# Weight halves of a dense layer kept in device memory after their first split, and fetched into a ring of three buffers

## The edit

A weight tile is split only at its first use, which lies in the first block for all but the last `w_down` generation. After that split both halves are stored to `w_split` in device memory (1 MB each), and every later use fetches the two halves, 2 MB, ready made. Each side has a ring of three 1 MB buffers in which plain, high and low tiles take the next place in turn, seen under two types (`twice`). A fetch into a place waits for what was there: for the split if it was plain, for TensorE, and for the store after a first use, if it was a half. In a later use the high half is fetched one generation ahead and the low half once TensorE is done with the generation before. The split of a first use also waits until the halves before it on its side are stored. TensorE now waits for the high half at the start of a generation and for the low half before the third pass; the passes of `w_out` and `w_down` are reordered so that the low half comes third. The code of the d side mirrors that of the u side and is left out; so are the up and down matmuls, whose waits change like those of `w_out`.

```diff
+    def twice(self, name, shape):
+        with self.nc.sbuf_tensor(f"{self.tag}_{name}_raw", shape, F32) as plain:
+            pass
+        return plain, self.sb(name, shape, F32R)
...
+class Weights:
+
+
+    def __init__(self, side, seen):
+        self.gens = weight_gens(side)
+        self.first, self.slot, self.count, self.over, self.splits = [], {}, {}, {}, [0]
+        held, loads = [], [0, 0, 0]
+        for i, gen in enumerate(self.gens):
+            first = gen not in seen and (gen[0] != "out" or on_u("out", gen[1]) == (side == "u"))
+            if first:
+                seen[gen] = side, i
+            self.first.append(first)
+            self.splits.append(self.splits[-1] + first)
+            for part in ("raw", "hi", "lo") if first else ("hi", "lo"):
+                n = len(held)
+                self.slot[i, part] = n % 3
+                self.over[i, part] = held[n - 3] if n >= 3 else None
+                held.append((i, part))
+                if part == "raw" or not first:
+                    loads[n % 3] += 1
+                    self.count[i, part] = 16 * loads[n % 3]
...
-        ur = m.sb("ur", [P, KC, FG])
-        uh = m.sb("uh", [P, KC, FG], F32R)
-        ul = m.sb("ul", [P, KC, FG], F32R)
-        dr = m.sb("dr", [P, FC, D])
-        dh = m.sb("dh", [P, FC, D], F32R)
-        dl = m.sb("dl", [P, FC, D], F32R)
+        ru, wu = m.twice("wu", [P, 3, KC * FG])
+        rd, wd = m.twice("wd", [P, 3, KC * FG])
...
+            def piece(gen, half):
+                kind, g = gen
+                return w_split[{"out": 0, "up": OG, "down": OG + NFG}[kind] + g, :, half]
+
+            def plain(gen):
+                kind, g = gen
+                if kind == "down":
+                    return w_down[g * FG:(g + 1) * FG, :].rearrange("(f p) n -> p f n", p=P)
+                return (w_out if kind == "out" else w_up)[:, g * FG:(g + 1) * FG].rearrange("(c p) n -> p c n", p=P)
+
+            def stored(gen):
+                side, i = first_use[gen]
+                if side == "u":
+                    sp.wait_ge(s_us, 32 * wts_u.splits[i + 1])
+                else:
+                    sp.wait_ge(s_ds, 32 * wts_d.splits[i + 1])
...
             def up_loads():
-                i = 0
-                for b in range(MB + 1):
-                    groups = [] if b == MB else [("out", g) for g in range(OG) if on_u("out", g, b)]
-                    groups += [("down", NFG - 1)] if b else []
-                    groups += [] if b == MB else [("up", g) for g in range(1, NFG)]
-                    for kind, g in groups:
-                        yield -80e3 if i == 0 else gen_start(plan.u_end, i - 1)
-                        if i:
-                            sp.wait_ge(s_ul, 2 * i)
-                        if kind == "down":
-                            sp.dma_start(ur2, w_down[g * FG:, :].rearrange("(c p) n -> p c n", p=P)).then_inc(s_ur, 16)
+                def vacated(i, part):
+                    if wts_u.over[i, part]:
+                        q, what = wts_u.over[i, part]
+                        if what == "raw":
+                            sp.wait_ge(s_ul, 2 * wts_u.splits[q + 1])
                         else:
-                            src = (w_out if kind == "out" else w_up)[:, g * FG:(g + 1) * FG]
-                            sp.dma_start(ur[:], src.rearrange("(c p) n -> p c n", p=P)).then_inc(s_ur, 16)
-                        i += 1
+                            sp.wait_ge(s_full, plan.u_end[q])
+                            if wts_u.first[q]:
+                                sp.wait_ge(s_us, 32 * wts_u.splits[q + 1])
+
+                for i, gen in enumerate(wts_u.gens):
+                    yield -80e3 if i == 0 else gen_start(plan.u_end, i - 1)
+                    if wts_u.first[i]:
+                        vacated(i, "raw")
+                        at = wts_u.slot[i, "raw"]
+                        sp.dma_start((raw_f if gen[0] == "down" else raw_k)[0][at], plain(gen)).then_inc(s_u[at], 16)
+                    else:
+                        stored(gen)
+                        vacated(i, "hi")
+                        at = wts_u.slot[i, "hi"]
+                        sp.dma_start(raw(wu[:, at]), piece(gen, 0)).then_inc(s_u[at], 16)
+                    if i and wts_u.first[i - 1]:
+                        sp.wait_ge(s_ul, 2 * wts_u.splits[i])
+                        for half, part in enumerate(("hi", "lo")):
+                            sp.dma_start(piece(wts_u.gens[i - 1], half), raw(wu[:, wts_u.slot[i - 1, part]])).then_inc(s_us, 16)
+                    if not wts_u.first[i]:
+                        yield gen_start(plan.u_end, i)
+                        vacated(i, "lo")
+                        at = wts_u.slot[i, "lo"]
+                        sp.dma_start(raw(wu[:, at]), piece(gen, 1)).then_inc(s_u[at], 16)
...
+            def high_ready(side, i):
+                if side == "u" and wts_u.first[i]:
+                    pe.wait_ge(s_uh, 2 * wts_u.splits[i + 1])
+                elif side == "u":
+                    pe.wait_ge(s_u[wts_u.slot[i, "hi"]], wts_u.count[i, "hi"])
...
-                if j == 0 and on_u("out", gg, b):
-                    pe.wait_ge(s_ul, 2 * (up_gen("out", b, gg) + 1))
-                elif j == 0:
-                    pe.wait_ge(s_dl, 2 * (down_gen("out", b, gg) + 1))
-                hi, lo = (uh, ul) if on_u("out", gg, b) else (dh8, dl8)
+                side, i = ("u", up_gen("out", b, gg)) if on_u("out", gg, b) else ("d", down_gen("out", b, gg))
+                if j == 0:
+                    high_ready(side, i)
+                hi, lo = halves(side, i, by_k)
                 n = 0
-                for q, (xx, ww) in enumerate(((xh, hi), (xh, lo), (xl, hi))):
+                for q, (xx, ww) in enumerate(((xh, hi), (xl, hi), (xh, lo))):
                     for c in range(KC):
                         if n:
                             yield plan.start[k] + n * T_256
+                        if j == 0 and q == 2 and c == 0:
+                            low_ready(side, i)
...
             def up_splits():
                 for i in range(MB * UGENS):
+                    if not wts_u.first[i]:
+                        continue
                     yield gen_start(plan.u_end, i)
-                    act.wait_ge(s_ur, 16 * (i + 1))
+                    at, to = wts_u.slot[i, "raw"], wts_u.slot[i, "hi"]
+                    act.wait_ge(s_u[at], wts_u.count[i, "raw"])
                     if i:
                         act.wait_ge(s_full, plan.u_end[i - 1])
-                        act.wait_ge(s_ul, 2 * i)
+                        act.wait_ge(s_ul, 2 * wts_u.splits[i])
+                        if wts_u.first[i - 1]:
+                            act.wait_ge(s_us, 32 * wts_u.splits[i])
                     for k in range(2):
-                        c = slice(4 * k, 4 * k + 4)
-                        act.activation(uh[:, c], ur[:, c], ACT.Copy).then_inc(s_uh, 1)
+                        c = slice(1024 * k, 1024 * k + 1024)
+                        act.activation(wu[:, to, c], ru[:, at, c], ACT.Copy).then_inc(s_uh, 1)
...
             def up_rests():
                 for i in range(MB * UGENS):
+                    if not wts_u.first[i]:
+                        continue
+                    at, hi, lo = [wts_u.slot[i, part] for part in ("raw", "hi", "lo")]
                     for k in range(2):
                         yield gen_start(plan.u_end, i)
-                        c = slice(4 * k, 4 * k + 4)
-                        pool.wait_ge(s_uh, 2 * i + k + 1)
-                        pool.tensor_tensor(ul[:, c], ur[:, c], raw(uh[:, c]), ALU.subtract).then_inc(s_ul, 1)
+                        c = slice(1024 * k, 1024 * k + 1024)
+                        pool.wait_ge(s_uh, 2 * wts_u.splits[i] + k + 1)
+                        pool.tensor_tensor(wu[:, lo, c], ru[:, at, c], raw(wu[:, hi, c]), ALU.subtract).then_inc(s_ul, 1)
...
+    w_split = scratch("w_split", OG + 2 * NFG, P, 2, KC * FG)
```

More of the change, by code:

```diff
@@ L1247, in up_banks, with weight_gens @@
     return [(f, i) for i in cuts for f in range(FC)] if g == 0 else [(f, i) for f in range(FC) for i in cuts]
+def weight_gens(side):
+    gens = []
+    for b in range(MB + 1):
+        if side == "u":
+            gens += [] if b == MB else [("out", g) for g in range(OG) if on_u("out", g, b)]
+            gens += [("down", NFG - 1)] if b else []
+            gens += [] if b == MB else [("up", g) for g in range(1, NFG)]
+        elif b < MB:
+            gens += [("out", g) for g in range(OG) if not on_u("out", g, b)]
+            gens += [("up", 0)] + [("down", g) for g in range(NFG - 1)]
+    return gens
+class Weights:
[17 more added lines that the diff above has]
+                    self.count[i, part] = 16 * loads[n % 3]
 CHAIN = 3000.0
@@ L1327, in weave, with phase_stream @@
     streams.to(plan.total + 1e9)
-def phase_stream(nc, qT, kT, vS, ident, diag_mask, mix, x, w_out, norm_g, w_up, w_down, y):
```

(135 more changed lines are left out.)

## What the kernel has to compute

```python
proj = rmsnorm(x, norm1_g) @ w_in                  # front phase: gated linear attention, and q, k, v
o_sb = sb_prompt(sq, sk, sv)                       # stick-breaking attention, 8 heads of 64, blocks of 128 queries
mix  = concatenate([og, o_sb])                     # og: gated linear attention, 512 wide; o_sb: 512 wide
h = x + mix @ w_out                                # 1024 x 1024
u = rmsnorm(h, norm2_g) @ w_up                     # 1024 x 4096
y = h + square(relu(u)) @ w_down                   # 4096 x 1024
```

## The kernel as it stood

| | before |
|---|---|
| time, median of 3 runs | 3195.88 us |
| time of the profiled execution | 3199.01 us |
| its span in the profile | 3197.2 us |
| busy TensorE matmul, VectorE, ScalarE, GpSimd | 3002.1, 1930.0, 1858.6, 1106.6 us |
| mean granted TensorE clock | 0.973 of full speed |
| high halves on ScalarE (`st_dh`, half of the generations) | 180 pieces, 180.7 us, 1051 ns each |
| low halves on GpSimd (`st_ul` and `st_dl`) | 360 pieces, 860.5 us, about 2.41 us each |
| weight fetches `st_ur`, `st_dr` | 1024 KB each, 5.0 to 5.2 us from issue to landing |
| read from and written to device memory | 355.03 and 68.55 MB |
| first matmul on a low half of the u side in the first block | starts at 911.9 us |
| first matmul on the first block's last `w_down` low half | starts at 1265.7 us |

### One profiled run, no edit

The page is one execution under the profiler, slowest core; times in us unless marked ns, Lnnn a source line. Parts: engine busy times, 40 slices in busy tenths (PEclk is TensorE's granted clock), DMA queues, the critical chain, the costliest instruction groups (busy, mean ns, idle before and its releaser), DMA issues. The chain is left out here.

```text
span 3197.2 us, 47143 instructions
## 1 busy us (share of the span) xinstructions
PE 3002.1 (94%) x17166; PEld 2547.9 (80%) x17166; DVE 1930.0 (60%) x3481; ACT 1858.6 (58%) x3441; POOL 1106.6 (35%) x642
## 2 busy tenths in 40 slices
PE   8999999999679989999999998998999999999999
PEld 6877788777578878877888877777788888779998
DVE  3655646557457756666675776777757677653333
ACT  4444434443468876766665777677657666653443
POOL 0321514114236663333333322222232333234665
PEclk9999999999779999999999999999999999999999
DMA  6664746544545543333333332232233433333443
GB/s 197 181 192 152 216 135 178 166 130 114 189 137 193 178 161 124 113 115 106 109 106 107 109 117 92 93 98 83 97 126 129 139 119 108 105 117 119 132 140 114
DMA packets 316071, 426.65 MB, mean 133 GB/s; under 512 B 18289, under 2 KB 227202, under 8 KB 314818
## 3 DMA queue, kind: packets, MB, share of 16 engines
q1 hardware_dynamic: 315842, 423.64, 41.9%
HBM read 355.03 MB, written 68.55 MB: 132 GB/s over the span
## 5 line engine op out<-in xcount | busy, mean ns | idle before, releaser
L2010 POOL TENSOR_TENSOR st_ul<-st_ur,st_uh 128x1024 fp32r<-128x1024 f32 x180 | 430.2, 2412 | 823.5 <-ACT st_uh L1797 823.5
L2017 POOL TENSOR_TENSOR st_dl<-st_dr,st_dh 128x1024 fp32r<-128x1024 f32 x180 | 430.3, 2413 | 612.0 <-ACT st_dh L1807 612.0
L1981 DVE TENSOR_TENSOR st_ya<-st_ya,st_dp 128x512 f32<-128x512 f32 x544 | 365.0, 681 | 108.4 <-PE st_dp L1697 106.3
L1891 DVE TENSOR_TENSOR_SCAN st_g<-st_z,st_g,st_a 128x511 f32<-128x511 f32 (+2 forms) x336 | 369.8, 1100 | 0.8 <-issue 0.2
L1968 DVE TENSOR_TENSOR st_tl<-st_dp,st_th 128x512 fp32r<-128x512 f32 (+2 forms) x168 | 96.8, 576 | 436.9 <-ACT st_dp L1845 436.8
L536 PE MATMUL fr_pj<-fr_wl,fr_xh 128*128 128x512 f32 x816 | 332.5, 408 | 0.0
L1697 PE MATMUL st_dp<-st_dh,st_tl 128*128 128x512 f32 x1020 | 331.3, 399 | 0.0
L1697 PE MATMUL st_dp<-st_dh,st_th 128*128 128x512 f32 x1020 | 330.7, 399 | 0.0
L536 PE MATMUL fr_pj<-fr_wh,fr_xh 128*128 128x512 f32 x816 | 326.0, 400 | 4.2 <-DVE fr_xl L846 4.2
L1697 PE MATMUL st_dp<-st_dl,st_th 128*128 128x512 f32 x1020 | 329.7, 398 | 0.0
L536 PE MATMUL fr_pj<-fr_wh,fr_xl 128*128 128x512 f32 x816 | 323.6, 397 | 0.0
(11 more groups left out here) (174 smaller groups left out, 6213.6 us busy)
## 6 DMA issues: line engine op xcount, KB each, us to landing
st_ur<-in_w_up SPq DMA_DIRECT2D x75, 1024.0 KB, 5.2
st_dr<-in_w_down SPq DMA_DIRECT2D x75, 1024.0 KB, 5.0
fr_wr<-in_w_in SPq DMA_DIRECT2D x96, 512.0 KB, 4.6
st_v<-v_split SPq DMA_DIRECT2D x72, 256.0 KB, 5.4
v_split<-fr_vs SPq DMA_DIRECT2D x21, 512.0 KB, 3.8
st_ur<-in_w_out SPq DMA_DIRECT2D x10, 1024.0 KB, 5.1
st_dr<-in_w_out SPq DMA_DIRECT2D x10, 1024.0 KB, 5.2
fr_xb<-in_x SPq DMA_DIRECT2D x17, 512.0 KB, 4.7
```

What stands on the lines that cost most here:

```text
L1891: ins = dve.tensor_tensor_scan(g[:, u % 2, n - 2::-1], z[:, u % 2, n - 1:0:-1], a[:, u % 2, n - 2::-1], g[:, u % 2, n - 1:n], ALU.add, ALU ...
L1981: dve.tensor_tensor(part, part, dp[:, k % BANKS], ALU.add).then_inc(s_fd, 1)
L2010: pool.tensor_tensor(ul[:, c], ur[:, c], raw(uh[:, c]), ALU.subtract).then_inc(s_ul, 1)
L2017: pool.tensor_tensor(dl[:, k], dr[:, k], raw(dh[:, k]), ALU.subtract).then_inc(s_dl, 1)
```

## Timing with the edit

New time over old: 0.9882, so faster.

The changed kernel took 3158.91 us (median of 4 runs, 3155.45 to 3162.54) beside 3196.64 us for the kernel before (4 runs): a ratio of 0.9882 with a 95% interval of 0.9865 to 0.9899, 38 us or 1.2% faster. The profiled execution after the change took 3157.03 us, its span is 3155.2 us.

A forecast was written before the change was run, and what follows sets the result against it. TensorE was taken to bound the kernel once attention runs beside the dense layers. From 3196 us, 45 won in later blocks and 25 lost in the first gave 3176; it predicted 3172 us, 8 times in 10 between 3125 and 3225.

The forecast's parts named there:

- The gain: Later blocks: removing the splits wins half of TensorE's 91.5 us of waits for attention's `st_wl`, about 45 us.
- ScalarE's 2.01 us and GpSimd's 4.74 us per generation: Weight splits: one generation holds these engines so long, feeding the `st_wl` waits; about 300 and 690 us of work go.
- The fetches of 2 MB stay hidden: Later blocks: 2 MB fetched per generation instead of 1 adds some 70 GB/s to 102 to 109, below about 317.
- The loss: First block: 105 MB plus about 15 MB other traffic at 317 GB/s takes 379 us against 354, 25 us lost.
- The way to slower: First block: 4 MB stores per generation pair, about 6 us over 17 pairs, 100 us lost, 3250 us; slower given 0.22.

## Looking back

### Why the prediction was right, with both its terms less than half of what was measured

**Main cause.** The kernel became 38 us faster because the weight splits after the first block are gone: with both left out of later generations and nothing else of the change made, the stretch from the first block's end to the last block's `w_out` (the middle stretch below) took 1558.6 us against 1659.4 before, and the changed kernel takes 1559.8 there. The stores in the first block, 423 us long instead of 364, took 59 of the 100 us back.

**Direction and time.** Forecast: 3172 us, 24 us faster, from 45 us won in the later blocks and 25 lost in the first; that sum gives 3176, and the forecast does not say where its last 4 us come from. Measured: 3158.91 us, 38 us faster. Parts of the profiled spans: front +1, first block +59, middle stretch -100, last stretch -3, in all, before rounding, -42. The forecast named the right causes in both places. Its two terms were each less than half of the measured ones; that the time came so near is in part luck, since the 34 us missed in the loss made up for 34 of the 55 missed in the gain.

**The gain, "half the 91.5 us" that TensorE waited for attention's `st_wl`, "about 45", was 100.** Of the 91.5 us only 62.4 lay in the middle stretch, and there they fell to 6.5: 56 us, nearly all of them and not half. Three things were left out. TensorE's other waits in that stretch, most of them for a tile of attention's output (9.9 us before, none after), gave 16 us more; its idle time of every kind fell from 83.3 to 11.6 us. The granted clock rose: by stretches of 20 us, its shortfall from full speed, summed over their length, was 22.8 us before and 1.8 us after (1.00 is full speed, 2.4 GHz; a lower value is a mean with time at 1.2 GHz). The lowest stretches before, at 0.83, began at 1725, 1985 and 2405 us and held 2.0, 3.6 and 4.3 us of idle time; one at 2165 us with 3.3 us stayed at 1.00, so what decides it is not shown. 72 and 21 us are 93 of the 100; the last 7 are not traced.

**Two engines, not one.** The forecast named ScalarE's 2.01 us and GpSimd's 4.74 us per generation, the latter beside a VectorE operation that took 2.22 us instead of 0.16, and did not say which counts. In kernels that left out one of them in later generations, GpSimd's halves alone gave 71 us of the middle stretch and ScalarE's alone 70, where leaving out both gave 101: the two don't add. Attention's chain passes both engines, and TensorE's waits for it fell from 60.7 us (1270 to 2850 us) to 20.2 and 19.1 us with either split gone, to 6.6 us with both. A slack in the chain that hides one hold-up but not two would read like this; that slack was not measured by itself. That GpSimd holds up VectorE by reading SBUF beside it is what the Trainium skill, in "SBUF — State Buffer" under "Who interferes with whom", says of a VectorE instruction with two SBUF inputs. The traces agree: 704 ns on average for the 128x1 operation with two SBUF inputs in the kernel before, 160 without GpSimd's pieces, while the 128x1 operation with one input in PSUM took 155 ns in both.

**The fetches of 2 MB stay hidden: right.** From 1500 to 2500 us the DMA share rose from between 0.32 and 0.34 to 0.52, at 183 to 186 GB/s, and the middle stretch was as short as in the kernel that fetches 1 MB and splits nothing there.

**The loss, "25 us", by 120 MB at 317 GB/s, was 59.** Two errors in this term worked against each other. The bytes were too few: the first block moved 131 MB (310 GB/s times 422.8 us), which at the forecast's 317 GB/s are 413 us, 59 more than its 354. So with the right bytes the sum would have met the measured loss, but by luck, for the rate was too low: in the block's middle the engines reached 361 to 378 GB/s at a share of 0.98 to 1.02, as these two stretches of the changed kernel show (start:end, length, busy us and instructions of TensorE, its weight loads, VectorE, ScalarE and GpSimd, then granted clock, DMA share, GB/s):

```profile
1029.00:1071.00 42.00, 34.97 (x210) 31.46 (x209) 23.95 (x43) 26.91 (x55) 18.88 (x8) 0.92 1.01 378
1071.00:1113.00 42.00, 35.21 (x217) 31.12 (x215) 24.67 (x46) 30.41 (x60) 22.47 (x10) 0.96 0.98 365
```

At 370 GB/s, 131 MB are 354 us, no more than the block took before. What a total over the block leaves out is that with the engines full every fetch is late while work waits for it. Without the stores the block took 356.4 us; with the same bytes stored from a constant tile, so that no split waits for a store, 403.9 us; with that wait, 422.9 us. TensorE's idle time in the block was 32, 67 and 81 us in these three, and its busy time 324, 337 and 342 us for as many matmuls, at a granted clock of 0.96, 0.91 and 0.91.

So of the 66 us that the stores cost, some 47 come with the bytes: plain tiles land after 8 us in place of 5, ScalarE, whose splits then waited 37 us for them in the kernel with the constant tile, starts attention's steps late, and near the block's end TensorE stood 18.0 us for a tile of attention's output, against 8.1 without stores. Some 19 come of the splits' wait for the store, which stands in ScalarE's queue ahead of attention (69 us of ScalarE's time in 21 waits). The parting is rough: the kernel with the constant tile had its stores cut in two, which alone may lengthen the queue, and a fetch into a place that held a half still waited there for the stores, which counts in the 47.

**The way to slower**, 6 us of stores not hidden for each of 17 pairs of generations, 100 us in all, named the right cause; the block came out 59 us longer.

The Trainium skill, in "DMA: Bandwidth & Descriptors" under "Specifications", lists a limit of about 358 GB/s between device memory and one core, which is a memory stack's rate divided between two cores. The 42 us stretches at 378 GB/s in the changed kernel, and at 393 GB/s in the one with split stores, reads and writes together, are above that, so this limit did not hold for the one core here; the measurement decides.

### What to carry to other kernels

A small job that sits in an in-order queue ahead of a dependent chain can cost more than the idle time that is traced to it: here 62 us of traced waits went with a gain of 100, as other waits and 21 us of granted clock went with them. When two engines delay the same chain, freeing either may give most of the gain, so their shares must not be added; here leaving out one of the two gave 70 of 100 us. When results are cached in device memory, look at the one stage that writes them: a total of bytes over the stage says too little when the DMA engines are full. Count its bytes in full, and look for engines that wait in order for a store or a late fetch ahead of another chain; taking out the wait for the stores gave 19 of 66 us here.

### What the runs showed of the hardware that had not been expected

- In the kernel before, an operation of VectorE on 128x1 elements took up to 2243 ns, 14 times its usual 160, when both its inputs were in SBUF and GpSimd was at work there; operations with an input in PSUM did not change (155 ns, and 685 to 687 ns for the 128x512 one that makes `st_wl`).
- The rate that a DMA share stands for is not fixed: 0.42 went with 133 GB/s (317 at a full share) in the kernel before, 1.01 with 378 GB/s after it, and 1.04 with 393 GB/s where the stores came from a constant tile. What sets it was not tried.
